# Other places and another order for the first recurrent stage of a two-layer hybrid decoder

**Trace summary.** The page is one execution under the profiler, slowest core; times in us unless marked ns, Lnnn a source line. Parts: engine busy times, 40 slices in busy tenths (PEclk is TensorE's granted clock), DMA queues, the critical chain, the costliest instruction groups (busy, mean ns, idle before and its releaser), DMA issues.

```text
span 1556.5 us, 23713 instructions; the slowest of 8 cores (1549.3 to 1556.5 us)
## 1 busy us (share of the span) xinstructions
PE 1471.1 (95%) x9480; PEld 927.5 (60%) x9480; DVE 758.2 (49%) x1322; ACT 759.8 (49%) x1270; POOL 157.7 (10%) x302
## 2 busy tenths in 40 slices
PE   4688799999999999999999989999999999999996
PEld 2345466665666666666666556666666666666664
DVE  4777221376567622732156667882462226664213
ACT  3887212435679834621244557994551134453122
POOL 1001110101011101011010101110101100111100
PEclk9898999999999999999999999999999999999998
DMA  8757896537886666959282768754968737385901
GB/s 165 139 87 123 134 150 103 89 61 135 158 136 109 120 108 119 197 86 161 52 143 48 130 130 143 126 100 97 168 148 135 136 57 121 61 159 83 169 16 76
DMA packets 47918, 181.93 MB, mean 117 GB/s; under 512 B 5312, under 2 KB 5312, under 8 KB 47296
## 3 DMA queue, kind: packets, MB, share of 16 engines
q0 software_dynamic: 42912, 156.26, 61.0%
q1 hardware_dynamic: 4896, 24.16, 4.7%
HBM read 327.49 MB, written 9.14 MB: 216 GB/s over the span
## 4 chain that ended last, share of the span: by engine, by line
PE 85%; DMA 6%; ACT 5%; DVE 3%; issue 1%; POOL 0%; SPq 0%; POOLq 0%; DVEq 0%; ACTq 0%
PE PS L501 85%; DMA WR<-wts 5%; ACT AR L463 2%; DVE AR L463 1%; ACT L463 1%; DVE HNT L463 1%; DMA X<-xin 0%; DVE X L463 0%; DVE Y L463 0%; ACT SQ L463 0%; POOL WR L468 0%; ACT RSTD L463 0%; ACT SIL L463 0%; DVE G L463 0%; ACT Y L463 0%
## 5 line engine op out<-in xcount | busy, mean ns | idle before, releaser
L501 PE MATMUL PS<-HNT,WR 128*128 128x355 bf16 (+4 forms) x6144 | 966.0, 317 | 35.1 <-DMA WR<-wts 28.4
L501 PEld LDWEIGHTS PS<-HNT,WR 128*128 128x128 bf16 x6144 | 603.8, 99 | 386.6 <-DMA WR<-wts 32.7
L501 PE MATMUL PS<-AR,WR 128*128 128x355 bf16 (+1 forms) x2304 | 359.7, 314 | 12.3 <-ACT AR L463 12.0
L501 PEld LDWEIGHTS PS<-AR,WR 128*128 128x128 bf16 x2304 | 223.0, 97 | 140.9 <-ACT AR L463 13.2
L463 DVE TENSOR_TENSOR AR<-SIL,PS 128x355 bf16<-128x355 f32 (+1 forms) x264 | 135.4, 522 | 326.6 <-PE PS L501 306.2
L468 POOL DMA_DIRECT2D WR<-wts x298 | 157.5, 533 | 1320.6 <-PE PS L501 1307.0
L463 ACT ACTIVATE SIL<-PS 128x355 f32<-128x355 f32 (+1 forms) x264 | 121.1, 466 | 337.8 <-PE PS L501 326.9
L463 ACT ACTIVATE Y<-PS,PST 128x355 f32<-128x355 f32 (+1 forms) x192 | 106.8, 556 | 256.9 <-PE PS L501 256.9
L463 ACT ACT_TABLE_LOAD x113 | 145.0, 1283 | 3.0 <-PEq L391 1.1
L463 DVE TENSOR_TENSOR Y<-Y,RSTD 128x1420 f32<-128x1420 f32 (+2 forms) x50 | 78.5, 1574 | 106.0 <-ACT RSTD L463 105.9
L501 PE MATMUL PS<-G,WR 128*128 128x355 bf16 (+1 forms) x768 | 122.8, 319 | 4.3 <-DVE G L463 2.9
(11 more groups left out here) (46 smaller groups left out, 438.3 us busy)
## 6 DMA issues: line engine op xcount, KB each, us to landing
WR<-wts POOLq DMA_DIRECT2D x298, 512.0 KB, 9.8
yout<-X SPq DMA_DIRECT2D x10, 710.0 KB, 10.9
Y<-xin SPq DMA_DIRECT2D x8, 710.0 KB, 11.2
HNT<-xin SPq DMA_DIRECT2D x4, 1420.0 KB, 13.7
X<-xin SPq DMA_DIRECT2D x4, 355.0 KB, 5.9
X<-xin SPq DMA_DIRECT2D x2, 710.0 KB, 13.0
yout<-X SPq DMA_DIRECT2D x4, 355.0 KB, 2.3
PST<-pst SPq DMA_DIRECT2D x1, 460.0 KB, 8.2
```

The lines of the kernel that those rows point to most:

```text
L501: return e.matmul(out(), now(lhsT), now(rhs), start=a, stop=z)
```

**Timings so far.**

| | before |
|---|---|
| time, median of 3 | 1556.54 us (1555.96 to 1556.73) |
| profiled execution: time / span | 1558.04 / 1556.5 us |
| PE (TensorE matmul) busy | 1471.1 us, 95% |
| ScalarE (ACT) / VectorE (DVE) busy | 759.8 / 758.2 us, 49% each |
| activation table loads | 113, 1283 ns each |
| weight loads | 298 of 512 KB |
| spans of the eight cores | 1549.3 to 1556.5 us |

**Task.**

```python
def _rglru_block(x, conv_buf, h0, w_in, conv_w, conv_b, ga_w, ga_b, gx_w, gx_b, lam, w_out):
    z = x @ w_in                                   # (B, T, 2*D_RNN)
    gate, xr = z[..., :D_RNN], z[..., D_RNN:]
    xc, new_buf = _causal_dwconv(conv_buf, xr, conv_w)   # width 4
    xc = xc + conv_b
    # _rglru: r, ig = sigmoid of block-diagonal 256x256 products of xc
    #         a = exp(-8 r softplus(-lam)); h = a * h + sqrt(1 - a^2) * (ig * xc)
    hs, hT = _rglru(xc, h0, ga_w, ga_b, gx_w, gx_b, lam)
    y = (hs * jax.nn.gelu(gate)) @ w_out
    return y, new_buf, hT

# per layer i, with the mixer of layer 0 above and of layer 1 a short convolution
x = x + _rmsnorm(m, norm_mix_post[i])
f = _swiglu(_rmsnorm(x, norm_ffn_pre[i]), ffn_w_gate[i], ffn_w_up[i], ffn_w_down[i])
x = x + _rmsnorm(f, norm_ffn_post[i])
```

**Patch.** The first group's RG blocks take their arena cells from tables of their own: eight units, with five different places for the gelu output (`GG0`) and four for gates and decay (`RB0`), where there were three of each. The second tile's first norm is listed behind the first RG block, and not marked urgent, where both norms stood ahead of all blocks. The product that sums squares over partitions (`norm_rstd`) may take any PSUM bank. `SKEW`, the distance of the two tiles in the short convolution, goes from six units to eight. The scheduler's constants differ: `JF` 8 for 10, `X_GATE` 3 for 2 (the weight slot behind which the second tile's input is loaded), `TABLE_HOLD` 4 for 7, and no random offsets. The switches `GP_...` are 0, so nothing moves to GpSimd.

```diff
@@ -44,10 +44,17 @@
 W_FF1 = 63
 W_DN1 = 85
 W_ALL = 96
-JF = 10
-X_GATE = 2
-SKEW = 6
+JF = 8
+X_GATE = 3
+SKEW = 8
 PRE_FOLD = 0
+GP_U = 0
+GP_G = 0
+GP_X = 0
+GP_S = 0
+GG0 = (0, 4, 44, 54, 22, 44, 54, 22)
+RB0 = (10, 64, 76, 32, 64, 76, 32, 64)
+PN1 = 0
 PRE_TO = 4
 BIAS_R = -100000
 CELL = 178
@@ -156,9 +163,9 @@
 DMA_BOTH = 60e3
 DMA_LAT = 2.0
 TABLE_US = 1.28
-TABLE_HOLD = 7.0
-SEED = 319044
-SPREAD = 20
+TABLE_HOLD = 4.0
+SEED = 1
+SPREAD = 0
 F_SILU, F_GELU, F_TANH, F_EXP, F_LN = {18}, {11}, {0, 11, 18}, {0, 6}, {6}
 
 
@@ -451,8 +458,10 @@
             c = FC * n + j
             return cell_bf(c)[:, 0, :], ("A", c)
 
-        RGF = [{"GG": c, "XC": c + 4, "XCB": c + 8} for c in (44, 54, 22)]
-        RGB = [{"RR": c, "IG": c + 4, "AA": c + 8} for c in (64, 76, 32)]
+        RGF = [{"GG": c, "XC": c + 4, "XCB": c + 8} for c in (44, 54)]
+        RGB = [{"RR": c, "IG": c + 4, "AA": c + 8} for c in (64, 76)]
+        RGF0 = [{"GG": g, "XC": c + 4, "XCB": c + 8} for c, g in zip((44, 54, 22) * 3, GG0)]
+        RGB0 = [{"RR": c, "IG": c + 4, "AA": c + 8} for c in RB0]
         SCS = [{"CG": c, "CV": c + 3, "CC": c + 6, "CS": c + 8} for c in (0, 9, 22, 31)]
 
         def now(a):
@@ -476,6 +485,12 @@
 
         def TT(out, in0, in1, op, n, reads, writes):
             return OP("dve", "tensor_tensor", out, in0, in1, op=op, reads=reads, writes=writes, us=0.155 + 1.042e-3 * n)
+
+        def TTP(on, out, in0, in1, op, n, reads, writes):
+
+            if not on:
+                return TT(out, in0, in1, op, n, reads, writes)
+            return OP("pool", "tensor_tensor", out, in0, in1, op=op, reads=reads, writes=writes, us=0.1 + 2.0e-3 * n)
 
         def STT(out, in0, sc, in1, op0, op1, n, reads, writes):
             return OP("dve", "scalar_tensor_tensor", out, in0, sc, in1, op0=op0, op1=op1, reads=reads, writes=writes,
@@ -586,7 +601,7 @@
                reads=list(dict.fromkeys(keys(dst) + keys(src))), writes=keys(dst))
 
         def norm_rstd(q, sz, todo=range(KC)):
-            b, r = buf("PS", 1, 4), buf("RSTD")
+            b, r = buf("PS"), buf("RSTD")
             MM([(bank(b, sz), b(), sz, [(ONES[:, :], lambda c=c: SQ[:, q.i + c // 4, c % 4, 0:sz], [q(c // 2 / 2), "ONES"])
                                         for c in todo])])
             R = lambda: RSTD[:, r.i, 0:sz]
@@ -594,14 +609,14 @@
             ACTF(R, R, AF.Exp, sz, [r()], [r()], scale=-0.5)
             return R, r()
 
-        def pre_norm(g, n, row, layer, mixer, xv=None, xk=None, parts=2):
+        def pre_norm(g, n, row, layer, mixer, xv=None, xk=None, parts=2, calm=False):
 
             sz = TILES[g * NTILE + n][1]
             hn = NTILE + n if mixer and layer == 0 else n
             if xv is None:
                 xv = lambda c, m: X[:, n, c:c + m, 0:sz]
                 xk = lambda c, m: XK(n, c // 2, (c + m + 1) // 2)
-            P.urgent = True
+            P.urgent = not calm
             q = buf("SQ", 2)
             w = KC // parts
             for c in range(0, KC, w):
@@ -686,7 +701,7 @@
         def rg_block(g, n, blk, unit, copy=-1):
             sz, tp, hs, sl, lastp = tile_info(g, n)
             P.shift()
-            F, B = RGF[unit % (2 if g else 3)], RGB[unit % (2 if g else 3)]
+            F, B = (RGF[unit % 2], RGB[unit % 2]) if g else (RGF0[unit], RGB0[unit])
             hn = NTILE + n
             cf = lambda nm, d, j: cells(d[nm] + 2 * j, 2)
             XC, GG, RR, IG, AA = (cell_f32(d[nm], 2) for d, nm in ((F, "XC"), (F, "GG"), (B, "RR"), (B, "IG"), (B, "AA")))
@@ -725,7 +740,11 @@
                     for k in range(3):
                         STT(xcs, XRS[:, :, k:k + ST], pcol(c, R_RGCW + k), xcs, ALU.mult, ALU.add, NSC, sk + xk + PK, xk)
                     COPY(OST[:, c, O_RGC_S:O_RGC_S + 48].rearrange("p (s t) -> p s t", t=3), XRS[:, :, 4:7], sk, [("OST", c)])
-            ACTF(XCB[:, :, 0:sz], XC[:, :, 0:sz], AF.Copy, 2 * sz, cells(F["XC"], 4), cells(F["XCB"], 2))
+            if GP_X and g == 0:
+                OP("pool", "tensor_scalar", XCB[:, :, 0:sz], XC[:, :, 0:sz], 1.0, 0.0, reads=cells(F["XC"], 4), writes=cells(F["XCB"], 2),
+                   us=0.1 + 0.8e-3 * 2 * sz, op0=ALU.mult, op1=ALU.add)
+            else:
+                ACTF(XCB[:, :, 0:sz], XC[:, :, 0:sz], AF.Copy, 2 * sz, cells(F["XC"], 4), cells(F["XCB"], 2))
             ACTF(GG[:, :, 0:sz], lambda: PS[:, bg.i:bg.i + 2, 0:sz], AF.Gelu_apprx_tanh, 2 * sz, [bg(0), bg(1)], cells(F["GG"], 4))
             wv, key = wslot(g, W_GATE + blk // 2, 8, 256, copy)
             for t, dst, dn in ((0, RR, "RR"), (1, IG, "IG")):
@@ -743,10 +762,13 @@
             v = RR[:, :, 0:sz]
             igv = IG[:, :, 0:sz]
             STT(igv, igv, 1.0, XC[:, :, 0:sz], ALU.add, ALU.mult, 2 * sz, ik + xk, ik)
-            ACTF(v, AA[:, :, 0:sz], AF.Square, 2 * sz, ak + rk, rk)
+            if GP_S and g == 0:
+                TTP(True, v, AA[:, :, 0:sz], AA[:, :, 0:sz], ALU.mult, 2 * sz, ak + rk, rk)
+            else:
+                ACTF(v, AA[:, :, 0:sz], AF.Square, 2 * sz, ak + rk, rk)
             ACTF(v, v, AF.Ln, 2 * sz, rk, rk, scale=-1.0, bias=1.0)
             ACTF(v, v, AF.Exp, 2 * sz, rk, rk, scale=0.5, bias=LNHALF)
-            TT(igv, igv, v, ALU.mult, 2 * sz, ik + rk, ik)
+            TTP(GP_U and g == 0, igv, igv, v, ALU.mult, 2 * sz, ik + rk, ik)
             cs = slice(2 * blk, 2 * blk + 2)
             if hs:
                 a0 = AA[:, :, sl:sl + NSC].rearrange("p j (s t) -> p j s t", t=ST)[:, :, :, 0]
@@ -765,7 +787,7 @@
                     COPY(OST[:, cs, O_RGH_P], RR[:, :, tp - 1], rk, ok)
             if hs:
                 COPY(OST[:, cs, O_RGH_S:O_RGH_S + NS], RR[:, :, sl:sl + NSC].rearrange("p j (s t) -> p j s t", t=ST)[:, :, :, ST - 1], rk, ok)
-            TT(G[:, n, cs, 0:sz], v, GG[:, :, 0:sz], ALU.mult, 2 * sz, rk + gk, [("G", 2 * blk, n), ("G", 2 * blk + 1, n)])
+            TTP(GP_G and g == 0, G[:, n, cs, 0:sz], v, GG[:, :, 0:sz], ALU.mult, 2 * sz, rk + gk, [("G", 2 * blk, n), ("G", 2 * blk + 1, n)])
 
         def sc_unit(g, n, c, unit):
             sz, tp, hs, sl, lastp = tile_info(g, n)
@@ -835,15 +857,15 @@
                         mixer_out(g + 1, n, W_RGO, R_NORM + 2, True)
                         pre_norm(g + 1, n, R_NORM + 4, 0, False)
 
-        for n in range(NTILE):
-            pre_norm(0, n, R_NORM, 0, True, parts=2 if n else 4)
-            if n == 0:
-                prepare()
+        pre_norm(0, 0, R_NORM, 0, True, parts=4)
+        prepare()
         unit = 0
         for n in range(NTILE):
             for blk in range(4):
                 rg_block(0, n, blk, unit)
                 unit += 1
+                if n == 0 and blk == PN1:
+                    pre_norm(0, 1, R_NORM, 0, True, calm=True)
             mixer_out(0, n, W_RGO, R_NORM + 2)
             pre_norm(0, n, R_NORM + 4, 0, False)
         P.bias = 100000
```

**Effect.** Change in run time: -0.49%.

| | before | after |
|---|---|---|
| time, median of 8 each | 1557.07 us | 1551.18 us |
| ratio | | 0.9951, 95% interval 0.9929 to 0.9972 |
| profiled execution: time / span | 1558.04 / 1556.5 us | 1551.47 / 1549.9 us |
| spans of the eight cores, median | 1552.0 us | 1543.1 us |
| PE busy | 1471.1 us | 1471.6 us |

The account below looks back on a forecast made before the run. TensorE was taken to bound the kernel, busy 1471.1 of 1556.5 us, with the RG chain limiting the opening from 40 to 120 us. Sum: 1556.5 - 10 + 3.5 = 1550 us, range 1538 to 1563.

Parts of the forecast that it names:

- less 10 in the opening: From 40 to 200 us, about half of TensorE's 21.0 us of waits on AR, SQ and G would go, 10 us.
- plus 3.5 elsewhere: From 200 to 1500 us, the new order of the program may lengthen the 16.9 us of waits; 3.5 us charged.
- waits on AR, SQ and G: From 40 to 200 us, TensorE's waits for RG tiles 11.4, squares 6.7 and gated output 2.9 us; about half would go.
- so little can be won there: From 200 to 1500 us, TensorE waits only 16.9 us in all, so the forecast saw little to win.
- The weight waits, left as they were: From 40 to 200 us, 12.6 us of weight waits unchanged: two loads fewer ahead, but 10 us less work to cover them.
- The strongest way to slower: Late second norm starves PE at 60 to 90 us, waits behind 200 us double: near 1565 us; slower overall 0.28.

**Why the total was right, and its terms were not.**

The forecast was 1550 us, and the median came to 1551.18 us, with a ratio of 0.9951. But the sum behind it (1556.5 us, less 10 in the opening, the first group's RG stages, plus 3.5 elsewhere) had both terms on the wrong side. Measured by the start of the k-th of TensorE's 9480 matmuls, median of the cores, the opening (up to the 1000th) came out 1.5 us later, not 10 earlier, and all that follows 10.3 us earlier, not 3.5 later. The two errors nearly cancel: that the total was hit is luck.

- **The main cause.** The gain comes from the lines that reorder the rest of the program (any PSUM bank for the norm's product, no random offsets, a shorter table hold), not from the new opening. With the opening put back and all else kept, the kernel took 1546.97 us, ratio 0.9931 (0.9915 to 0.9946), while TensorE's program behind the opening was the same, product for product; the whole change has 0.9951 (0.9929 to 0.9972). Median over the cores, the last matmul came 11.6 us earlier than before without the new opening and 8.8 us earlier with it.
- **The step that failed: "Of the 21.0 us of waits on AR, SQ and G I expect about half to go, 10 us".** These are TensorE's waits from 40 to 200 us for RG tiles, for squares and for the gated output; the forecast thought that more places for the opening's tiles would let its blocks start sooner. On the profiled cores these waits came to 24.1 us after: those for G fell (2.9 to 1.0), those for squares hardly (6.7 to 6.0), and those for RG tiles that ScalarE makes rose from 11.4 to 17.1. With the opening alone the 1000th matmul came 2.0 us earlier, and that kernel took 1554.45 us, ratio 0.9973. ScalarE had not been short of places: from 40 to 140 us it waited 2.3 us for VectorE before its RG tiles, so no more than that was to be had from places that VectorE still reads. After, it waited 0.5 us, but loaded tables 16 times for 14, 2.6 us more. It was busy 70.3 of the 80 us from 40 to 120 us, and the forecast took a full engine for a lack of places. That ScalarE's work is the limit there was read from the traces, and not tried by itself.
- **From 200 to 1500 us TensorE waits only 16.9 us, "so little can be won there", and for the new order "I charge 3.5 us".** This is the place of the whole gain. Two things were missed. A wait of 2 us costs more than 2 us: around the norm at 386 us PE idled 2.7 us (median of the cores) and ran on at a granted clock of 0.5, and removing that one wait was worth 4.4 us. And the waits sit in three kinds of places, each of which one setting moves:
  1. *The bank range of the norm's product (any PSUM bank, where it had banks 4 to 7): 4.4 us in the first group and about 1 us in the second.* With any bank allowed, the product runs before the last short-convolution unit, which then covers the norm. Every kernel with the wide range is 4.4 to 4.5 us better from the 2000th to the 2100th matmul, and none without it gains there. The forecast took no account of this line. The whole change without it took 1557.32 us, ratio 0.9997 (0.9986 to 1.0008): in the new order the second group loses 4.4 us by it, not 1.
  2. *No random offsets, about 5 us of idle time at the second group's weight wait.* The offsets had swapped neighbouring units, which freed weight slots later, and made units call for weights against the order of loading. With the wide bank range PE idles 7.0 us there with the offsets, 5.6 with the short convolution put in list order, 6.1 with the feed-forward put in list order, and 2.1 without offsets. The forecast took the loss of the offsets for a risk. On top of the bank range it was worth 5.7 us by the last matmul, and only the two together gain: the bank range alone gives 1.0006 (0.9995 to 1.0017), both 0.9958 (0.9945 to 0.9972).
  3. *The shorter table hold (how long an activation that needs another table is held back): about 2 us from 430 to 555 us, and 4 us at 1000 us that the new order would else lose.* With bank range and no offsets, and the hold still at 7 us, ten RG activations pass in front of a SiLU that TensorE waits for (2.3 us and a stretch at low clock); by the matmuls it costs 4.2 us, and the kernel with the hold of 4 and the skew of 8 has no such wait. From the 2300th to the 3100th matmul that kernel and the whole change gain 2.4 us, and the one with the hold of 7 gains 0.1. Hold and skew were not parted on the chip. With a skew of 6 in the whole change, the built program differs on TensorE only by a swap of neighbouring convolution units, so that the hold is the likelier of the two. It pays although table loads go up: 122 loads in the whole change for 113 before, 11.5 us more of them on ScalarE. The Trainium skill, "ScalarE: Activation LUTs", section "What ACT_TABLE_LOAD costs", gives about 1283 ns for a load, and this trace agrees (1283 ns on average). It adds a drain of about 1380 ns to each switch; here the next activation starts 0.02 us after the load (load from 995.74 us for 1.28, SiLU at 997.04), and the one ahead ends 0.02 us before it, so no run here shows that drain, and a switch costs 1.3 us.
- **The weight waits, left as they were because two loads fewer stand ahead but "two units (2 x 16 matmuls of 317 ns, 10 us)" less work covers them.** The sum counts overlapping matmuls one after the other: 16 of them take 2.61 us in the trace, so two units are 5.2 us. The waits themselves fell from 12.6 to 9.6 us from 40 to 200 us, and moved behind it: the whole change waits at 420 us, where the kernel before did not, and loses 2.7 us there.
- **The strongest way to slower, that the late second norm starves PE and the new order doubles the waits behind 200 us.** The first half is seen in part: by the 600th matmul the whole change is 11.3 us behind, and 9.8 us of it are made good by the 1000th. Since two filling units now run later, the 600th is not the same work in both; how much is the norm and how much the units was not parted. The waits of the rest fell, from 16.9 to 10.9 us.
- **Left open.** With the old rest the new opening is 2.0 us ahead at the 1000th matmul and 5.0 at the last; with the new rest it is 0.6 us behind the old opening there and 2.8 at the last. The larger part of both differences arises at weight waits far behind the opening, since the loads come at other times; what moves them was not tried. Skew was not timed by itself.

**What to carry to other kernels.**

Lay two traces over each other by work done (the k-th matmul), not by time: it shows in one table where a schedule gains and gives back, and it split here a gain that a look at the edited stage would have put in the wrong place. Before crediting a stage with room, ask what the releaser itself waited for: where it is nearly full, as ScalarE was here (70.3 of 80 us), more buffers can win no more than its own waits for a reader, 2.3 us. And a constraint on buffers, an order of units and an order of loads act together: the wider bank range alone gave nothing here (1.0006), since PE only came sooner to the next wait, and list order for the short convolution or the feed-forward alone left the weight wait at 5.6 and 6.1 us, where both together brought it to 2.1.

**What the runs showed of the hardware.**

- A short wait can bring down TensorE's granted clock for longer than the wait lasted. Before, on the slowest core, PE stood still 2.3 us in three waits from 383.4 to 386.6 us, and from 386.6 to 393.4 us the trace grants it half of full speed, the lower level of 1.2 GHz. Where the same work was covered, the window from 380 to 395 us had a granted clock of 1.00.
- The weight wait differs by core in one and the same execution: in the kernel with the bank range and the short convolution in list order, from 2.9 to 7.2 us, and its spans from 1546.4 to 1561.5 us. In the kernel before it goes from 3.3 to 6.4 us, in the whole change from 0.7 to 3.2. The time of the slowest core moved less than the median of the cores did: 5.9 us by the times, 8.8 by the last matmul.
